# Moving the streamed tiles one place later and spreading the second-layer gathers over more steps

### What does this kernel compute?

```python
def blk(tb):                                   # tb: tokens x 1024
    q = jnp.einsum("td,de->te", tb, wq).reshape(-1, 8, 2, 128)
    sc = jnp.einsum("thjd,hjnd->thjn", q, subkeys)
    s1, i1 = lax.top_k(sc[:, :, 0], 16)
    s2, i2 = lax.top_k(sc[:, :, 1], 16)
    cand = s1[..., :, None] + s2[..., None, :]
    cidx = i1[..., :, None] * 128 + i2[..., None, :]
    best, sel = lax.top_k(cand.reshape(-1, 8, 256), 16)
    idx = jnp.take_along_axis(cidx.reshape(-1, 8, 256), sel, axis=-1)
    g = jax.nn.softmax(best, axis=-1)
    ue, ve = jnp.take(u, idx, axis=0), jnp.take(v, idx, axis=0)   # rows of 1024 floats
    a = jax.nn.gelu(jnp.einsum("thkd,td->thk", ue, tb), approximate=False)
    return jnp.einsum("thk,thkd->td", g * a, ve)
```

### What does the change do?

The streamed places are 6 and 7 (tiles 5 and 6) in place of 5 and 6 (tiles 4 and 5). The steps without v rows of their own are then 672 to 928 in place of 544 to 800. The v gathers of all tiles before (672 of them) no longer follow their u gathers at a distance of 40 steps, but go evenly over steps 40 to 968; those of the last tile keep the distance of 40. The rings for transposed indices and weights grow so that they can wait. The first streamed tile's 16 first-half builds lie between steps 803 and 929, the second's come one per step from 931 on, and the chunks and second-half builds fill steps 947 to 1088 (before: the second tile's one per two steps from 803, chunks from 835 to 1046). The rest makes room in memory (`picksT`, `subln`).

```diff
-STREAMED = (5, 6)
+STREAMED = (6, 7)
...
-LAST_CHUNK = 1046
+LAST_CHUNK = 1088
...
-def by_row(step):
-
-    return not PASSED[0] <= step < PASSED[1]
+def row_step(v):
+
+    return v if v < PASSED[0] else v + PASSED[1] - PASSED[0]
+
+
+def v_step(v):
+
+    return V_LAG + (v * PASSED[1] // PASSED[0] if v < PASSED[0] else row_step(v))
+
+
+V_AT = {v_step(v): v for v in range(V_SLOTS)}
+IDX_RING, W_RING = 8, 6
...
 def tile_end(at):
 
-    return FIRST[at + 1] * TOPK - 1 + V_LAG
+    return v_step(v_of(FIRST[at + 1] * TOPK) - 1)
...
-        self.idxT = [keep(f"G_idxT{i}", [P, BLOCK], I32) for i in range(3)]
+        self.idxT = [keep(f"G_idxT{i}", [P, BLOCK], I32) for i in range(IDX_RING)]
...
-        self.wT = [keep(f"G_wT{i}", [P, BLOCK]) for i in range(2)]
+        self.wT = [keep(f"G_wT{i}", [P, BLOCK]) for i in range(W_RING)]
...
-        self.picksT = [sb(ctx, f"T_picksT{i}", [P, 3, P]) for i in range(n)]
+        self.picksT = [sb(ctx, "T_picksT", [P, 3, P]), self.dist[:, 3 * P:6 * P].rearrange("p (j k) -> p j k", k=P)]
...
-            ticks.append((ready[1] + 1 + 2 * g, ("build", 1, 0, g)))
-        start = ready[1] + 2 * units + 1
+            ticks.append((ready[1] + 1 + g, ("build", 1, 0, g)))
+        start = ready[1] + units + 1
...
-            if k >= V_LAG and by_row(k - V_LAG):
-                self.gather_v(pool, v_of(k - V_LAG))
+            if k in V_AT:
+                self.gather_v(pool, V_AT[k])
...
+        spread_at = {v_step(BLOCK * b + 3) - 8: b for b in range(V_SLOTS // BLOCK)}
...
-            if c == 2 and n % 2 == 0 and 2 <= n <= GROUPS_ALL and by_row(TOPK * (n - 2)):
-                self.spread(act, n - 2)
+            if k in spread_at:
+                self.spread(act, spread_at[k])
...
-            v = k - V_LAG
-            if v >= 0 and v % 4 == 3 and v < U_SLOTS and by_row(v):
-                self.weigh_rows(pe, v)
+            if k in V_AT and V_AT[k] % 4 == 3:
+                self.weigh_rows(pe, V_AT[k] // 4)
```

More of the change, by code:

```diff
@@ L227 @@
 V_SLOTS = U_SLOTS - (PASSED[1] - PASSED[0])
-def by_row(step):
-    return not PASSED[0] <= step < PASSED[1]
 def v_of(step):
     return step - max(0, min(step, PASSED[1]) - PASSED[0])
+def row_step(v):
[3 more added lines that the diff above has]
+V_AT = {v_step(v): v for v in range(V_SLOTS)}
+assert len(V_AT) == V_SLOTS
+IDX_RING, W_RING = 8, 6
 class Ring:
@@ L290, in memory @@
         self.g_o, self.neg_lam = keep("g_o", [P, VD]), keep("neg_lam", [P, 1])
-        self.lam_sum, self.lam_exp, self.subln = keep("lam_sum", [P, 2]), keep("lam_exp", [P, 2]), keep("subln", [P, VD])
+        self.lam_sum, self.lam_exp = keep("lam_sum", [P, 2]), keep("lam_exp", [P, 2])
         self.A, self.C, self.D, self.E, self.F = [], [], [], [], []
@@ L744, in gather_v @@
         j = QUADS * (m % 4) + m // 4
-        self.gather(pool, self.v_rows[ring.slot[v]], self.a["peer_v"], self.idxT[b % 3][:, j:j + 1], self.v_in[ring.slot[v]])
+        self.gather(pool, self.v_rows[ring.slot[v]], self.a["peer_v"], self.idxT[b % IDX_RING][:, j:j + 1], self.v_in[ring.slot[v]])
     def chunk_masks(self, pool):
@@ L802, in inputs_sp @@
                 eng.dma_start(self.lam_in[:, k, :], a[name].to_broadcast([P, DDH])).then_inc(self.later_in, 16)
-            eng.dma_start(self.subln[:, :], a["diff_subln"].to_broadcast([P, VD])).then_inc(self.later_in, 16)
+            eng.dma_start(self.g_o[:, :], a["diff_subln"].to_broadcast([P, VD])).then_inc(self.later_in, 16)
             eng.dma_start(self.b_gate[:, :, :], a["b_gate"].rearrange("p (b e) -> p b e", e=DC)).then_inc(self.later_in, 16)
@@ L1150, in constants_dve @@
         dve.drain().then_inc(self.lam_summed, 1)
-        dve.tensor_scalar(self.g_o[:, :], self.subln[:, :], 1.0 - LAM_INIT, None, ALU.mult)
+        dve.tensor_scalar(self.g_o[:, :], self.g_o[:, :], 1.0 - LAM_INIT, None, ALU.mult)
         dve.wait_ge(self.act_made, 1)
@@ L2081, in rank @@
                 dve.drain()
-                dve.transpose(self.idxT[v_of(TOPK * m) // BLOCK % 3][:, :], self.idx[m // 2 % 2][:, :]).then_inc(self.idx_turned, 1)
+                dve.transpose(self.idxT[v_of(TOPK * m) // BLOCK % IDX_RING][:, :], self.idx[m // 2 % 2][:, :]).then_inc(self.idx_turned, 1)
     def gate(self, dve, m):
@@ L2102, in weigh @@
         if n % 2:
-            if b >= 2:
-                dve.wait_ge(self.z_made, b - 1)
+            if b >= W_RING:
+                dve.wait_ge(self.z_made, b - W_RING + 1)
             dve.drain()
-            dve.transpose(self.wT[b % 2][:, :], self.weights[b % 2][:, :]).then_inc(self.w_turned, 1)
+            dve.transpose(self.wT[b % W_RING][:, :], self.weights[b % 2][:, :]).then_inc(self.w_turned, 1)
     def experts_dve(self, dve):
@@ L2147, in finish_sum @@
         x1 = self.x1
-        dve.wait_ge(self.weighed, v_of(tile_end(t) + 1 - V_LAG) // 4)
+        dve.wait_ge(self.weighed, v_of(TOPK * FIRST[t + 1]) // 4)
         dve.wait_ge(self.x1_in, PIECES[t + 1])
@@ L2216, in gate_exp, with spread @@
         act.activation(self.egate[:, :], self.best[:, :], ACT.Exp, bias=self.nbest[:, 0:1], accum_out=self.esum[:, 0:1]).then_inc(self.gate_exped, 1)
-    def spread(self, act, n):
-        b = v_of(TOPK * n) // BLOCK
-        z, first = self.zw[b % 2], 4 if GROUP[n][1] == SAMPLE else 0
+    def spread(self, act, b):
+        z, first = self.zw[b % 2], 4 if GROUP[row_step(BLOCK * b) // TOPK][1] == SAMPLE else 0
         act.wait_ge(self.w_turned, b + 1)
@@ L2226, in spread @@
             act.wait_ge(self.weighed, QUADS * (b - 1))
-        src = self.wT[b % 2][:, :].rearrange("p (g i) -> p g i", i=QUADS)
+        src = self.wT[b % W_RING][:, :].rearrange("p (g i) -> p g i", i=QUADS)
         for q in range(4):
@@ L2245, in experts_act @@
         h2_at = {TOPK * FIRST[at] - 20: at for at in range(1, TILES)}
-        x1_at = {TOPK * FIRST[at] + 58: at for at in range(TILES) if at not in STREAMED}
+        spread_at = {v_step(BLOCK * b + 3) - 8: b for b in range(V_SLOTS // BLOCK)}
+        x1_at = {v_step(v_of(TOPK * FIRST[at])) + 18: at for at in range(TILES) if at not in STREAMED}
         for k in range(STEPS):
@@ L2281, in experts_pe, with weigh_rows @@
             yield
-    def weigh_rows(self, pe, step):
-        at, quad = GROUP[step // TOPK][0], v_of(step) // 4
+    def weigh_rows(self, pe, quad):
+        at = GROUP[row_step(4 * quad) // TOPK][0]
         b, i = divmod(quad, QUADS)
-        first, last_of = step == TOPK * FIRST[at] + 3, step == TOPK * FIRST[at + 1] - 1
+        first, last_of = 4 * quad == v_of(TOPK * FIRST[at]), 4 * quad + 4 == v_of(TOPK * FIRST[at + 1])
         if i == 0:
```

### What did one profiled run look like?

One profiled execution on the slowest core, in us unless ns is written; L12 is line 12 of the kernel. 1 busy time (PEld: TensorE's weight loads), 2 busy tenths in 40 slices (PEclk: granted clock), 3 DMA queues, 4 the chain that ended last, 5 costly groups with the idle time before them and its releaser, 6 DMA issues.

```text
span 4043.5 us, 41007 instructions
## 1 busy us (share of the span) xinstructions
PE 3172.8 (78%) x13101; PEld 1803.7 (45%) x13101; DVE 2501.7 (62%) x6368; ACT 913.4 (23%) x1918; POOL 2175.1 (54%) x1892
## 2 busy tenths in 40 slices
PE   8989987867789974669787778986534799889994
PEld 5667564534445431234444444543333533463331
DVE  2134346567866545656488886766999945695542
ACT  1235212234421110112144442211111200121000
POOL 1000034657766647756577776434655566676664
PEclk9999988977879997779887788998755699868997
DMA  6443387999999989989999999877976799989998
GB/s 218 126 140 104 138 282 261 387 354 392 383 350 410 367 339 368 405 327 378 362 379 371 378 394 404 320 241 260 340 262 214 245 405 420 404 283 367 420 420 315
DMA packets 520902, 1306.97 MB, mean 323 GB/s; under 512 B 47120, under 2 KB 243280, under 8 KB 520688
## 3 DMA queue, kind: packets, MB, share of 16 engines
q0 software_dynamic: 267264, 973.20, 63.5%
q1 hardware_dynamic: 213024, 289.45, 20.4%
q10 hardware_dynamic: 40400, 41.70, 3.1%
HBM read 1252.15 MB, written 52.02 MB: 323 GB/s over the span
## 4 chain that ended last, share of the span: by engine, by line
PE 41%; DVE 22%; DMA 16%; DVEq 6%; POOL 5%; issue 5%; ACT 3%; SPq 1%; ACTq 1%; POOLq 0%
DVE G_u_rows L2125 8%; PE scores L889 7%; DMA G_v_rows<-in_peer_v,G_idxT 7%; PE scores L1773 6%; PE scores L2395 5%; PE y_sum L2298 5%; PE scores L1777 4%; DMA T_chunks<-in_peer_v 3%; PE scores L1862 3%; POOL G_v_rows L765 3%; PE scores L1555 3%; POOL G_u_rows L765 2%; PE scores L1967 2%; DMA scratch_dkT<-A_dkT 2%; PE scores L1462 1%
## 5 line engine op out<-in xcount | busy, mean ns | idle before, releaser
L765 POOL DMA_INDIRECT G_u_rows<-in_peer_u,G_idx x1056 | 1269.6, 1202 | 937.0 <-DVE G_dots L2125 509.6
L2125 DVE CUSTOM_DVE_ANT_0 G_u_rows<-G_u_rows,G_h 128x1024 f32<-128x1024 f32 x1056 | 1268.6, 1219 | 353.6 <-DMA G_u_rows<-in_peer_u,G_idx 329.2
L765 POOL DMA_INDIRECT G_v_rows<-in_peer_v,G_idxT x800 | 890.8, 1114 | 512.5 <-PE y_sum L2298 280.6
L2298 PE MATMUL y_sum<-G_v_rows,G_zw 128*32 128x512 f32 x3200 | 496.8, 750 | 175.7 <-DMA G_v_rows<-in_peer_v,G_idxT 160.6
L2395 PE MATMUL scores<-T_chunks,T_spread_w 128*128 128x512 f32 x1024 | 465.9, 609 | 22.7 <-DMA T_chunks<-in_peer_v 20.1
L2395 PEld LDWEIGHTS scores<-T_chunks,T_spread_w 128*128 128x128 f32 x1024 | 192.4, 193 | 297.2 <-issue 243.0
L2298 PEld LDWEIGHTS y_sum<-G_v_rows,G_zw 128*32 128x32 f32 x3200 | 101.0, 126 | 447.1 <-issue 442.9
L889 PE MATMUL scores<-A_w_in,A_hT 128*128 128x256 f32 (+2 forms) x864 | 223.4, 419 | 24.0 <-DMA A_w_in<-in_w_in 16.6
L722 POOL MEMSET G_zw<- 128x1024 f32 x2 | 1.9, 964 | 397.0 <-SPq L684 397.0
L889 PEld LDWEIGHTS scores<-A_w_in,A_hT 128*128 128x128 f32 x864 | 169.3, 199 | 76.8 <-DMA A_w_in<-in_w_in 17.9
L1480 PE MATMUL turn<-ident,C_probs 128*128 128x128 f32 x635 | 131.9, 324 | 56.2 <-ACT C_pT L1588 47.8
(11 more groups left out here) (314 smaller groups left out, 4636.4 us busy)
## 6 DMA issues: line engine op xcount, KB each, us to landing
T_chunks<-in_peer_v SPq DMA_DIRECT2D x64, 1024.0 KB, 9.0
A_w_in<-in_w_in SPq DMA_DIRECT2D x24, 1024.0 KB, 14.0
D_w_gate<-in_w_gate SPq DMA_DIRECT2D x24, 1024.0 KB, 11.1
G_u_rows<-in_peer_u,G_idx POOLq DMA_INDIRECT x1056, 7.8
G_v_rows<-in_peer_v,G_idxT POOLq DMA_INDIRECT x800, 9.0
DF_w<-in_w_gate SPq DMA_DIRECT2D x12, 1024.0 KB
DF_w<-in_peer_wq SPq DMA_DIRECT2D x12, 1024.0 KB, 8.1
F_w_q<-in_peer_wq SPq DMA_DIRECT2D x12, 1024.0 KB, 6.6
```

The source lines that it names most:

```text
L765: pool.indirect_dma_start(out=buf[:, :], out_offset=None, in_=table, in_offset=bass.IndirectOffsetOnAxis(ap=rows, axis=0)).then_inc(signal ...
L2125: dve.tensor_tensor_reduce(out=self.u_rows[slot][:, :], in0=self.u_rows[slot][:, :], in1=self.h2[t % 2][:, :], scale=1.0, scalar=0.0, op0= ...
L2298: last = pe.matmul(self.ps_y[32 * c:32 * (c + 1), cols], self.zw[b % 2][:, lo:lo + 32], self.v_rows[self.ring_v.slot[4 * quad + c]][:, col ...
```

### How long did it take before?

| | |
|---|---|
| time, median of 3 | 4046.43 us (4039.32 to 4046.52) |
| profiled execution, its own time | 4045.18 us |
| its span | 4043.5 us |
| busy: PE / PEld / DVE / ACT / POOL | 78% / 45% / 62% / 23% / 54% |
| granted TensorE clock, mean | 0.843 |
| moved by DMA | 1306.97 MB, 323 GB/s over the span |
| L765 gathers of u (x1056) / of v (x800) | 1269.6 us / 890.8 us on POOL |

### What was predicted before the run?

The prediction took DMA to bound the kernel before step 584 and at the end, VectorE between. Its terms, -140 + 45 + 120 = +25 us, gave 4070 us, 8 times in 10 between 3990 and 4135.

### What happened to the run time?

Slower: a run takes 5.2% more time than it did.

| | before | after |
|---|---|---|
| time, median | 4041.98 us (8 runs, 4038.93 to 4046.52) | 4254.16 us (8 runs, 4242.2 to 4261.35) |
| ratio after to before | | 1.0523, 95% interval 1.0509 to 1.0536 |
| span of the profiled execution | 4043.5 us | 4259.7 us |

The change makes the kernel 212 us slower, 5.2%. The work is the same: 1306.97 MB, 13101 matmul records, 1056 and 800 gathers. The trace says when each part was done.

A forecast was written before the change was run, and what follows sets the result against it.

The forecast's parts named there:

- 140 us won up to step 584: Up to step 584: 394 v gathers in place of 544, 210 us at most by bytes at 374 GB/s, 140 taken.
- 45 us given back between steps 584 and 840: Steps 584 to 840: 185 more gathers (97 MB), most held by the gap in DMA use, about 45 us come back.
- 120 us lost behind step 840: Behind step 840: the stream squeezed into steps 947 to 1088, 960 us in place of 844, plus 120.
- +25: Whole kernel: sum of the three terms, -140 + 45 + 120 us, so 4070 us.
- from step 840 to the stream's first chunk: Steps 840 to 947, with most of the first-half builds moved here: about 260 us.
- the tail of the kernel before: End of the kernel before the change (222 dots), put at 844 us and compared with 960 after it.
- 700 us from step 947 to the end: Steps 947 to 1096: about 700 us, bound by TensorE and VectorE with DMA partly idle.
- The step that failed: Up to step 840: gathers costed by bytes, 150 x 524 KB at 374 GB/s removed, 97 MB put into the gap.
- The strongest way to the other side: Dense stages before step 584 prove wholly DMA-bound and give all 210 us: 4000 us; chance of faster overall 0.32.

### Why was the prediction right in direction and too small?

The prediction was slower, 4070 us between 3990 and 4135; measured were 4254.16 us. Its account was: 140 us won up to step 584 by taking 150 v gathers away, 45 us given back between steps 584 and 840 where 185 are put in, 120 us lost behind step 840 where the stream is squeezed; in sum +25. All three signs were right and all three sizes were too kind. By the two profiled executions they are -72, +82 and +206. That the direction came out right owes something to luck: the +25 was small beside the terms that it was left over from.

The 191 us between +25 and the +216 of the two executions are 68 us less won up to step 584, 37 more lost from there to step 840, 52 more from step 840 to the stream's first chunk (312 in place of 260) and 22 more from there to the end (722 in place of 700). Another 16 come from the tail of the kernel before, put at 844 us and measured from step 840 as 828, and the rounding of the tail's loss from 116 to 120 takes 4 off.

**The main cause of the slowdown is the later start of the stream.** The stream needs the picks of both streamed tiles. With the second tile one place later, its first chunk matmul came at 3538 us in place of 3207, 331 us later; from there to its last one took 701 us in place of 741, and what was left behind that 22 in place of 96. The squeeze into fewer steps could not shorten it, because it is a serial block: 128 chunks that take TensorE 466 to 476 us, and in the middle 133 to 155 us of builds on VectorE and TensorE. Nor did the steps hold it: the last dot product was done at 4048 us, 190 us before the last chunk matmul. Before, this block ran beside the gathers of some 210 steps, with the DMA share at 1.02, 0.88 and 1.02 (406 to 409 GB/s in the chunk stretches); after, only some 110 steps are left beside it, and DMA stands at 0.84, 0.69 and 0.72. With the stream moved and nothing spread, the kernel took 4238.68 us, 1.0484 times the time before (195 us more); with the gathers spread and the stream where it was, 4078.39 us, 1.0082 times (35 us more). That TensorE sets most of the block's length was shown by taking the chunk loads away: 64 us fewer, and then TensorE was busy 498 of 499 us in the two chunk stretches, which had taken 567. With half of the chunk matmuls left out the kernel took 94 us less. The prediction had this mechanism and nearly this price: 700 us from step 947 to the end were forecast, 722 us (3538 to 4260) measured. No run moved the stream without also squeezing its steps.

**The step that failed is the price of a gather, taken by its bytes.** The prediction costed gathers by their bytes at 374 to 401 GB/s, 1.3 to 1.4 us each, both where it took 150 of them away (140 us won, 72 measured) and where it put 185 in (45 us lost, 82 measured): it took the gap to be room for bytes and left out who issues them. From 2800 to 3400 us, where gathers are nearly the only traffic (210 of 222 MB), GpSimd gives out one per 1.49 us (402 in 600 us): 1.19 us on u rows, 1.12 on v rows, and about 0.3 us between. With half the bytes per v gather the stretch kept this pace (393 in 600 us, 290 in place of 370 GB/s), so the DMA share of 0.99 there did not mean that DMA held it. The Trainium skill, page "DMA: Bandwidth & Descriptors", section "SWDGE vs HWDGE vs iDMA", says that for DMAs issued from GpSimd a processor in it computes the descriptors in software. The trace fits that, since the pace of the gathers does not follow their bytes; it does not show what GpSimd does in this time.

At 1.72 gathers a step that pace is 2.57 us a step. Steps 840 to 930 took 234 us at it, 2.6 us each; with the stream moved alone, when no v gathers fall there, they took 184 us, 2.0 each, and step 840 to the first chunk 261 us, as forecast, in place of 312. So the 52 us there are the price of issuing. Between steps 584 and 840 it is about half of the loss: steps 675 to 840 took 426 us in place of 386, and 165 steps at 2.57 us are 424. The other 42 us came in steps 584 to 675 (316 us in place of 274), where dense work is still woven in and GpSimd is not full (175 us busy in 149 gathers). With half the bytes per v gather they still took 310 us; what held them no run separates.

**The early gain was half of what was taken.** 150 gathers fewer gave 72 us of the 210 us that their bytes would be at full DMA, where 140 were assumed. With the stream left in its place and the gathers spread, 174 fewer gave 66 us. DMA at 0.98 of its time and 368 GB/s looked like the limit of that part. It was one of several: with fewer gathers the part ran at 0.94 and 341 GB/s, and GpSimd's u gathers waited 498 us for VectorE's dot products in place of 213:

```profile
POOL G_u_rows L765 <- DVE G_dots L2125: 212.9, 62, 21.6
...
POOL G_u_rows L775 <- DVE G_dots L2135: 498.0, 153, 27.2
```

Halving the bytes of all v gathers on top of that gave only 24 us more. By these waits the dense work on TensorE, ScalarE and VectorE carries the steps there; no run took dense work out to show it.

**The strongest way to the other side** was that the early part is wholly DMA-bound and gives all 210 us. It was not, as the last paragraph shows.

### What carries over to other kernels?

Before a serial block of work is moved later so that something else fits better, ask what runs beside it now and what will be left to run beside it then: here its length did not shrink with the number of steps it was planned into, and what it had covered was done, exposed, before it started. A DMA share near 1 is not yet a limit whose relief comes back in full; look at how long the issuing engine and the compute engines behind it would take without it, and price gathers by the engine that issues them as well as by their bytes. Filling the idle DMA time did not pay here, since it lengthened the steps ahead of the block that sets the end.

### What did the runs show of the hardware?

Gathers of 128 rows, issued by GpSimd one right after the other, went out at about 1.49 us each, and at nearly the same pace (1.53 us) when the v gathers among them carried 262 in place of 524 KB. DMA showed a share of 0.99 at 370 GB/s with little beside gathers, and 1.02 at 406 to 409 GB/s with gathers and 1 MB chunk loads together. So a share near 1 tells neither that DMA is what holds a stretch nor how many bytes could still be moved.

With half of the chunk matmuls left out, TensorE waited for loads between pairs of chunks, busy 170 of 237 us where it had been 261 of 289, and its granted clock fell from 0.95 and 0.96 to 0.83 and 0.85 of the full 2.4 GHz (means of stretches, between its levels of 1.2 and 2.4 GHz). A pair's eight matmul records then often took 5.4 us in place of 3.65, and part of the gain was lost to that: half of the difference for each of 64 pairs, an estimate of some 56 us. The other way round, without the loads the clock was 0.99 and all the chunk matmuls took 452 us in place of 476. The Trainium skill, page "TensorE: Matmul & The Clock Gate", section "What's actually happening", says that the clock is gated by how busy the engine has been. The granted clock of these chunk stretches agrees, 0.99 without waits for loads and 0.83 with many. Busy time alone does not give it: in the stretch of builds it was 0.69 with TensorE busy 108 of 133 us.
